# State-space scan of a decoder trunk: the new states of the samples, two at a time in two row groups

**Profile.** How to read it: one execution, slowest core, us unless ns; L and a number is a source line. 1 busy time by engine, 2 the same in 40 slices (tenths; PEclk the granted TensorE clock), 3 DMA queues, 4 the chain that set the end, 5 groups by cost and what they waited for, 6 DMA issues and landing times. The chain is left out here.

```text
span 2086.5 us, 40155 instructions
## 1 busy us (share of the span) xinstructions
PE 2031.1 (97%) x15826; PEld 1932.7 (93%) x15826; DVE 1153.6 (55%) x1832; ACT 936.9 (45%) x1533; POOL 209.1 (10%) x362
## 2 busy tenths in 40 slices
PE   6999999999999999999999999999999999999996
PEld 5899999999999999999999999899888888999996
DVE  5647766546455464556545544654554565565446
ACT  7535455325334253245533335533555555444443
POOL 1001000010110101000010000020134333200000
PEclk9999999999999999999999999999999999999998
DMA  9487555564664655565555557386789888765842
GB/s 246 120 244 181 143 142 134 135 177 127 162 164 119 176 140 150 161 189 142 145 148 156 148 173 231 122 250 196 214 254 271 263 255 257 216 192 149 248 151 69
DMA packets 539533, 373.29 MB, mean 179 GB/s; under 512 B 14907, under 2 KB 509688, under 8 KB 538474
## 3 DMA queue, kind: packets, MB, share of 16 engines
q1 hardware_dynamic: 519666, 306.53, 53.1%
q0 software_dynamic: 19680, 64.20, 9.7%
HBM read 349.48 MB, written 21.19 MB: 178 GB/s over the span
## 5 line engine op out<-in xcount | busy, mean ns | idle before, releaser
L123 ACT ACTIVATE w_high<-w_raw 128x2048 fp32r<-128x2048 f32 x232 | 443.5, 1912 | 652.4 <-PE bank L172 592.4
L128 DVE TENSOR_TENSOR w_low<-w_raw,w_high 128x2048 fp32r<-128x2048 f32 x232 | 530.7, 2289 | 219.5 <-ACT w_high L123 219.3
L167 PE MATMUL bank<-x_hi,w_high 128*128 128x320 f32 x1664 | 495.1, 312 | 0.0
L167 PE MATMUL bank<-x_lo,w_high 128*128 128x320 f32 x1664 | 489.5, 309 | 0.0
L167 PEld LDWEIGHTS bank<-x_hi,w_high 128*128 128x128 f32 x1664 | 312.3, 188 | 1.1
L167 PEld LDWEIGHTS bank<-x_lo,w_high 128*128 128x128 f32 x1664 | 312.5, 188 | 0.2
L172 PE MATMUL bank<-x_hi,w_low 128*128 128x320 f32 x1664 | 260.9, 309 | 0.0
L172 PEld LDWEIGHTS bank<-x_hi,w_low 128*128 128x128 f32 x1664 | 248.3, 188 | 0.0
L167 PE MATMUL bank<-xo_x_hi,w_high 128*128 128x320 f32 x640 | 198.0, 323 | 1.9 <-issue 1.6
L167 PE MATMUL bank<-xo_x_lo,w_high 128*128 128x320 f32 x640 | 189.0, 309 | 0.0
L2211 POOL DMA_DIRECT2D value_pages<-in_cache_v x232 | 124.9, 538 | 213.0 <-issue 134.6
(11 more groups left out here) (452 smaller groups left out, 3487.4 us busy)
## 6 DMA issues: line engine op xcount, KB each, us to landing
w_raw<-in_ev_w_in SPq DMA_DIRECT2D x104, 1024.0 KB, 5.8
w_raw<-in_od_w_in SPq DMA_DIRECT2D x40, 1024.0 KB, 6.5
w_raw<-in_ev_w_out SPq DMA_DIRECT2D x32, 1024.0 KB, 6.0
key_pages<-in_cache_k SPq DMA_DIRECT2D x256, 128.0 KB, 3.0
value_pages<-in_cache_v POOLq DMA_DIRECT2D x232, 128.0 KB, 3.5
w_raw<-in_ca_w_kv SPq DMA_DIRECT2D x16, 1024.0 KB, 6.9
w_raw<-in_ca_w_q SPq DMA_DIRECT2D x16, 1024.0 KB, 5.8
w_raw<-in_od_w_out SPq DMA_DIRECT2D x16, 1024.0 KB, 5.9
```

The source lines that it names most:

```text
L123: self.nc.scalar.activation(self.w_high[n % HI][:], self.w_raw[n % RAW][:], ACT.Copy).then_inc(self.w_hi, 1)
L128: self.nc.vector.tensor_tensor(self.w_low[n % RAW][:], self.w_raw[n % RAW][:], self.w_high[n % HI][:].bitcast(F32), ALU.subtract).then_inc ...
L167: e.nc.tensor.matmul(out, hi[:, k, cols], rhs(k)[part], start=(k == 0 and part == 0), stop=False)
```

**Starting point.**

- median of 3 runs: 2090.99 us
- the profiled execution's own time: 2088.11 us
- its span: 2086.5 us
- TensorE (PE) busy: 2031.1 us, 97% of the span
- PE weight loads (PEld): 1932.7 us, 93%
- VectorE (DVE) busy: 1153.6 us, 55%
- ScalarE (ACT) busy: 936.9 us, 45%
- mean granted TensorE clock: 0.993 of full speed
- share of the chain that ended last: PE 34%, DVE 4%, ACT 1%
- load of one sample's state (32 in all), issue to landing: 3.2 / 4.7 / 9.5 us, least / median / most
- store of one sample's state, issue to landing: 2.7 us, median

**Task.**

```python
# per sample: Q = 8 tokens, one chunk, g = 4 groups, e = 8 heads of a group, p = 64, n = 128
xr = x * dt[..., None]
a_cs = jnp.cumsum(a_t, axis=-1)
decay_states = jnp.exp(a_cs[..., -1:] - a_cs)
states = jnp.einsum('bclgn,bcgel,bclgep->bcgepn', br, decay_states, xr)
...
# one chunk: new state = exp(sum of a) * h0 + states
h_final = exp(a_cs[..., -1]) * h0 + states
y_off = jnp.einsum('bclgn,bcgepn,bcgel->bclgep', cr, h0, jnp.exp(a_cs))
```

**Patch.** The samples are handled in the order 0 4 1 5 2 6 3 7. One N step now treats two samples, a and a + 4, every other tile: sample a's tokens lie in rows 0 to 31, those of a + 4 in rows 32 to 63, and each has its matmul with 32 rows of contraction, into a bank of its own. The mask has four patterns in place of eight. Loads and stores of the states follow the new order; the T steps stay one for each tile.

```diff
-    c[:64, C_BM:C_BM + 8] = (np.arange(64)[:, None] // TS) == np.arange(8)[None, :]
+    c[:64, C_BM:C_BM + 4] = (np.arange(64)[:, None] // TS) % 4 == np.arange(4)[None, :]
...
+    ORDER = (0, 4, 1, 5, 2, 6, 3, 7)
...
-        self.bmk = e.at("b_masked", 188.5, [TSA, NB, 128])
+        self.bmk = e.at("b_masked", 188.5, [TSA, 4, 128])
...
-            if 7 <= o < 15:
-                yield "N", g, o - 7
+            if o in (8, 10, 12, 14):
+                yield "N", g, o // 2 - 4
...
-            pool.dma_start(self.s0[q % 4][:], group_rows(d["state_ssm"], q % NB)[q // NB]).then_inc(self.s0_in[q % 4], 16)
+            pool.dma_start(self.s0[q % 4][:], group_rows(d["state_ssm"], self.ORDER[q % NB])[q // NB]).then_inc(self.s0_in[q % 4], 16)
...
         if kind == "N":
-            q = NB * g + a
+            q = NB * g + 2 * a
             if a == 0:
                 pe.wait_ge(s["bmk"], g + 1)
-            if a < 2:
                 pe.wait_ge(s["exped"], 6 * g + 6)
                 pe.wait_ge(s["es"], 4 * g + 4)
             else:
-                pe.wait_ge(s["new_out"], q - 1)
+                pe.wait_ge(s["new_out"], q)
             for i in range(4):
-                m = mm(e.bank[self.SP + a % 2][:, 128 * i:128 * i + 128], self.xd[0:TSA, 128 * i:128 * i + 128], self.bmk[:, a, :], start=True, stop=True)
+                for r in range(2):
+                    m = mm(e.bank[self.SP + r][:, 128 * i:128 * i + 128], self.xd[32 * r:32 * r + 32, 128 * i:128 * i + 128],
+                           self.bmk[32 * r:32 * r + 32, a, :], start=True, stop=True)
             m.then_inc(s["new"], 1)
-            pe.wait_ge(s["s0t"], q + 1)
             if a == 0:
                 pe.wait_ge(s["ce"], 4 * g + 4)
-            for hh in range(8):
-                p0, t = 64 * (hh % 2), hh // 2
-                c0 = t * TSA + TS * a
-                m = mm(e.bank[self.YO][p0:p0 + 64, c0:c0 + TS], self.s0t[q % 2][:, HD * hh:HD * hh + HD],
-                       self.ce[:, hh, TS * a:TS * a + TS], start=False, stop=True, skip_group_check=True)
-            m.then_inc(s["incoming"], 1)
+            for r in range(2):
+                b = self.ORDER[2 * a + r]
+                pe.wait_ge(s["s0t"], q + r + 1)
+                for hh in range(8):
+                    p0, c0 = 64 * (hh % 2), (hh // 2) * TSA + TS * b
+                    m = mm(e.bank[self.YO][p0:p0 + 64, c0:c0 + TS], self.s0t[r][:, HD * hh:HD * hh + HD],
+                           self.ce[:, hh, TS * b:TS * b + TS], start=False, stop=True, skip_group_check=True)
+                m.then_inc(s["incoming"], 1)
...
-            q = NB * g + a
-            dve.wait_ge(s["s0_turned"], q + 1)
-            dve.wait_ge(s["new"], q + 1)
-            for i in range(4):
-                x = self.s0[q % 4][:, i, :]
-                m = v.scalar_tensor_tensor(x, x, self.etot_hp[:, 4 * g + i, a:a + 1], e.bank[self.SP + a % 2][:, 128 * i:128 * i + 128],
-                                           ALU.mult, ALU.add)
-            m.then_inc(s["new_out"], 1)
+            dve.wait_ge(s["new"], 4 * g + a + 1)
+            for r in range(2):
+                q, b = NB * g + 2 * a + r, self.ORDER[2 * a + r]
+                dve.wait_ge(s["s0_turned"], q + 1)
+                for i in range(4):
+                    x = self.s0[q % 4][:, i, :]
+                    m = v.scalar_tensor_tensor(x, x, self.etot_hp[:, 4 * g + i, b:b + 1], e.bank[self.SP + r][:, 128 * i:128 * i + 128],
+                                               ALU.mult, ALU.add)
+                m.then_inc(s["new_out"], 1)
```

More of the change, by code:

```diff
@@ L879, in pool @@
             pool.dma_start(group_rows(d["ssm_prompt_o"], 0)[g], self.pst[:]).then_inc(s["pst_stored"], 16)
-            for b in range(NB):
-                q = NB * g + b
+            for i in range(NB):
+                q = NB * g + i
                 pool.wait_ge(s["new_out"], q + 1)
-                pool.dma_start(group_rows(d["ssm_sample_o"], b)[g], self.s0[q % 4][:]).then_inc(self.s0_stored[q % 4], 16)
+                pool.dma_start(group_rows(d["ssm_sample_o"], self.ORDER[i])[g], self.s0[q % 4][:]).then_inc(self.s0_stored[q % 4], 16)
                 if q + 4 < NB * GROUPS:
@@ L1163, in vector @@
             elif g:
-                dve.wait_ge(s["new"], NB * g)
+                dve.wait_ge(s["new"], 4 * g)
             v.tensor_tensor(by_head(self.xr), by_head(e.bank[self.XT]), wide(e.dt), ALU.mult)
@@ L1170, in vector @@
                 if g:
-                    dve.wait_ge(s["new"], NB * g)
-                v.tensor_tensor(self.bmk[:], self.btok[0:TSA, :].unsqueeze(1).to_broadcast([TSA, NB, 128]),
-                                e.const[0:TSA, C_BM:C_BM + NB].unsqueeze(2).to_broadcast([TSA, NB, 128]), ALU.mult).then_inc(s["bmk"], 1)
+                    dve.wait_ge(s["new"], 4 * g)
+                v.tensor_tensor(self.bmk[:], self.btok[0:TSA, :].unsqueeze(1).to_broadcast([TSA, 4, 128]),
+                                e.const[0:TSA, C_BM:C_BM + 4].unsqueeze(2).to_broadcast([TSA, 4, 128]), ALU.mult).then_inc(s["bmk"], 1)
             dve.wait_ge(s["cbm"], k + 1)
```

**Estimate beforehand.** TensorE, busy throughout the scan stretch, was taken to set the pace; 12 to 14 us from overlapping new-state records and 1 to 2 us from fewer matmul-kind changes made 15 us less: 2076 us, range 2070 to 2088.

**After the run.** Change in run time: -1.1%.

The changed kernel takes 2067.26 us (median of 4 runs, 2063.93 to 2068.94) against 2090.31 us of the kernel before (2089.61 to 2091.37). The ratio is 0.9888, with a 95% interval of 0.9876 to 0.9900: 23 us less. The profiled execution of after took 2063.93 us, its span is 2062.3 us.

What follows compares the result with a forecast made beforehand.

Steps and rivals of the forecast that it cites:

- TensorE sets the pace in the scan, and what is taken from it moves the end.: In the scan TensorE is busy for all of 130.00 us; time taken from it should leave the kernel's end earlier by as much.
- Half the rows save nothing by themselves; the gain depends on neighbours in different row groups running together.: New-state matmuls: 256 records keep 128 streamed columns, so halved rows alone save nothing; it pays if neighbouring row groups run together.
- At 80 to 90 ns from start to start, 256 records take 20 to 23 us in place of 34.6, so 12 to 14 us go.: New-state matmuls in the scan: pace taken from L1046, 90 ns a record in different column halves, against 145 ns busy time.
- Sixteen fewer changes between kinds of matmul may give 1 to 2 us more.: TensorE in the scan: sixteen fewer changes between kinds of matmul may save 1 to 2 us beyond the records' gain.
- The old state's share (0.57 us a sample) and the transposes are unchanged.: TensorE work beside the new-state matmuls: the old state's share, 0.57 us a sample, and the transposes stay as before.
- VectorE's mask and its updates lie off the path.: VectorE in the scan: its mask is halved and its updates come in pairs, off the path.
- The strongest way to slower: a state load that lands after its transpose wants it.: Pair buffers come free late; a 1 us wait in each of 16 pairs, without row-group overlap, would give about 2105 us.

**Why the prediction was wrong: the mechanism held, two of its sizes did not.**

The forecast was 2076 us (2070 to 2088), that is 15 us less. Measured were 2067.26 us, 23 us less.

The main cause of the gain is that the two samples' new-state matmuls, in different row groups (rows 0 to 31 and 32 to 63), run at the same time when they are neighbours. Two samples take 1.09 us, where one took 1.08. With the samples in pairs but all 64 rows in each matmul, the block took 1.98 us and the kernel 2084.15 us. With 32 rows each but one group after the other, the block took 1.64 us and the kernel 2082.94 us.

- *TensorE sets the pace in the scan, and what is taken from it moves the end.* Held: it is busy without a gap there before and after, 22.1 us less over the 16 pairs by the timeline, 24.2 us between the spans. The 2 us between these two lie behind the scan and are not the change's doing as far as the traces show.
- *Half the rows save nothing by themselves; the gain depends on neighbours in different row groups running together.* Held, as the two runs above show: alternating rows 0 to 31 with rows 32 to 63 takes 1.09 us for 16 records, the same 32-row matmuls group after group 1.64 us. The Trainium skill states it in "TensorE: Matmul & The Clock Gate", section "The mechanism": tiles in different row groups run concurrently, with starts a few ns apart. The trace agrees, at 6 or 7 ns.
- *"At 80 to 90 ns from start to start, 256 records take 20 to 23 us in place of 34.6, so 12 to 14 us go."* This step, the new states' block, failed in its size. The 256 records take 16 x 1.09 = 17.4 us, 68 ns each, so 17.1 us go by the timeline. Of these the overlap itself brings 14.2 us (a pair's block 1.98 us without it, 1.09 with it), close to what was forecast; the other 2.9 us come from two samples in one block (2 x 1.08 us down to 1.98). The estimate took the 90 ns of another line, whose neighbours lie in different column halves and whose busy time also holds entries and tails. And it read 135 ns a record as the pace. It is an average: the records of a block are 111 ns apart, plus about 0.2 us to get from the first record to the second (entry) and 0.2 us from the last to what follows (tail). Two that run together share the 111 ns, and a pair shares entry and tail as well.
- *"Sixteen fewer changes between kinds of matmul may give 1 to 2 us more."* This step failed too. Beside the block, the steps in pairs give 0.18 us a pair at the transposes (a second sample's transposes go straight over to the tile, 0.35 us instead of 0.53) and 0.11 us at the old states' share: 4.6 us. With the 2.9 us of the shared block it is 7.5 us, against 1 to 2, that come from taking samples in pairs and not from the overlap; the run with pairs and 64 rows shows 0.48 us a pair, 7.7 us. The 1 to 2 us stood on no row. One such cost was measured by itself: with all 128 rows in the matmuls of the kernel before, so that the array's tile no longer changes in front of a block, each of the 32 steps was 0.19 us shorter and the kernel took 2083.73 us against 2090.02. The Trainium skill names such a cost in "TensorEngine Tiling (Array Packing)", section "Key Properties": a change of the tiling mode, not just of the tile, drains TensorE. The trace agrees that the change costs time, 0.19 us a step.
- *The old state's share (0.57 us a sample) and the transposes are unchanged.* Nearly: two shares in a row take 1.03 us, not 1.14, and every second group of transposes is 0.18 us shorter, the 4.6 us above.
- *VectorE's mask and its updates lie off the path.* Held: PE waits for neither in the scan of either kernel.
- *The strongest way to slower: a state load that lands after its transpose wants it.* It did not happen. The loads took 9.5 us at most, as before, and no wait of PE for one is in the trace.

The two terms together are 17.1 + 4.6 = 21.7 us, where the forecast had 12 to 14 and 1 to 2, in all 15: that is 6.7 of the 8 us missed. Both lay on the same side, so a range that reached only 6 us below the forecast was too narrow.

What stays open: the run without row groups is 16.9 us slower than the changed kernel, its blocks alone account for 14.2. The remaining 2.7 us fit the short falls of the clock that its profile shows in the scan and that of the changed kernel does not. The mean granted clock of its six timed runs was 0.988 to 0.993, against 0.991 to 0.994 in the four of the changed kernel, but the falls of the runs without a profile were not counted. With one group after the other it was 0.988 to 0.990 in all six; there a block that costs 8.8 us more and a lower clock together make 15.7 us. Why some kernels and some executions have these falls in the scan and others not stays open.

**What to carry to other kernels.**

Short contractions of independent work (64 tokens that a mask splits into samples) are worth placing in different row groups with a bank each, and their matmuls must alternate between the groups: here two cost what one did, while all of one group and then all of the other kept only part of the gain. To size such a step, take the distance between the starts inside a block, and entry and tail of the block apart from it; a block's time over its count of records mixes the two. Where small matmuls stand between large ones, count the changes of the array's tile: here using rows that hold zeros was 6.3 us faster than leaving them out.

**What the runs showed of the hardware that was not expected.**

- Matmuls with 128 rows ran faster in place than with 64, since they spare the change of the array's tile: 0.43 + 0.99 us against 0.53 + 1.08 us for transposes and block, 6.3 us over the kernel (2083.73 us against 2090.02).
- With row groups issued one after the other, three records of a block, not one, started 4 to 6 ns beside another: 1.64 us for 16 records, against 1.98 us in one group of rows.
- TensorE's clock fell from 2.4 to 1.2 GHz for a moment five times in the scan, in two of the kernels with paired steps (granted clock 0.83 to 0.87 over 10 us), although TensorE was busy without a gap. In the falls of the scan TensorE had just run a pair's small matmuls (1.98 or 1.64 us of new parts and 1.03 us of old states' shares), and where it was read from the timeline a fall cost 1.55 us. The scan of the kernel before, with one sample in a step, shows none, nor does the one profiled execution of the changed kernel, whose new parts take 1.09 us.
- Such a fall is not tied to the edit. Between 260 and 270 us, ahead of the scan, where TensorE runs the same code in all five kernels, the granted clock was 0.83 in the profiles of the two kernels above and of the kernel with 128 rows, again behind small matmuls (64 in 2.0 us), and 1.00 in those of the kernel before and of the changed kernel.
